# Expert weights of the first layer: one expert per ring slot in 8 KB runs instead of two half experts in 4 KB runs, awaited and released a whole pass at a time

**Trace summary.** The page is one execution under the profiler, slowest core; times in us unless marked ns, Lnnn a source line. Parts: engine busy times, 40 slices in busy tenths (PEclk is TensorE's granted clock), DMA queues, the critical chain, the costliest instruction groups (busy, mean ns, idle before and its releaser), DMA issues.

```text
span 1594.3 us, 22619 instructions
## 1 busy us (share of the span) xinstructions
PE 1334.7 (84%) x9032; PEld 840.3 (53%) x9032; DVE 545.0 (34%) x1195; ACT 406.9 (26%) x626; POOL 68.5 (4%) x140
## 2 busy tenths in 40 slices
PE   6999998999999899998699999999767556556555
PEld 2878996544545554354388999999312112112112
DVE  2427775434223122231364665653301001001001
ACT  3437753111111011111164346353200000000001
POOL 1950000000000000000000000000000000000000
PEclk9999999999999899999899999999887979788878
DMA  9995269799999999999933443546999999999996
GB/s 350 302 310 190 106 211 394 299 385 411 414 413 409 397 407 412 410 413 412 377 123 110 155 159 137 181 161 248 422 413 417 421 414 416 422 415 416 422 415 241
DMA packets 144668, 523.36 MB, mean 328 GB/s; under 512 B 14568, under 2 KB 18816, under 8 KB 119488
## 3 DMA queue, kind: packets, MB, share of 16 engines
q1 hardware_dynamic: 139856, 518.69, 83.1%
q0 software_dynamic: 4576, 2.95, 0.8%
q10 hardware_dynamic: 144, 0.44, 0.1%
HBM read 520.96 MB, written 1.06 MB: 327 GB/s over the span
## 4 chain that ended last, share of the span: by engine, by line
PE 50%; SPq 23%; DMA 18%; DVE 3%; issue 3%; ACT 2%; DVEq 0%; ACTq 0%
PE psum L1939 16%; SPq L642 9%; SPq L575 7%; DMA ring<-in_w_up_e_dram 6%; PE psum L2371 6%; SPq L638 6%; DMA ring<-in_w_exp_up_dram 5%; PE psum L2308 3%; DMA ring<-in_w_exp_down_dram 3%; PE psum L2427 3%; PE psum L2813 2%; PE psum L2171 1%; PE psum L1952 1%; PE psum L2677 1%; PE psum L2297 1%
## 5 line engine op out<-in xcount | busy, mean ns | idle before, releaser
L1939 PE MATMUL psum<-arena_r,ring_r 128*128 128x256 f32 x2400 | 294.3, 283 | 7.3 <-PE psum L1939 2.4
L1939 PEld LDWEIGHTS psum<-arena_r,ring_r 128*128 128x128 f32 x2400 | 286.9, 190 | 14.8 <-issue 10.8
L2371 PE MATMUL psum<-ring,arena 128*32 128x512 f32 (+1 forms) x1152 | 189.5, 632 | 24.0 <-DMA ring<-in_w_up_e_dram 23.2
L1106 DVE TENSOR_TENSOR ring_r<-ring,ring_r 128x1024 fp32r<-128x1024 f32 x140 | 163.1, 1221 | 94.2 <-ACT ring_r L742 93.5
L2813 PE MATMUL psum<-ring,arena 128*32 128x512 f32 x736 | 108.2, 718 | 58.6 <-DMA ring<-in_w_exp_up_dram 52.8
L742 ACT ACTIVATE ring_r<-ring 128x1024 fp32r<-128x1024 f32 x140 | 137.3, 1049 | 53.2 <-DMA ring<-in_w_in_dram 37.5
L2371 PEld LDWEIGHTS psum<-ring,arena 128*32 128x32 f32 (+1 forms) x1152 | 55.1, 126 | 138.8 <-issue 134.5
L2831 PE MATMUL psum<-ring,arena 128*32 128x512 f32 x384 | 65.8, 820 | 56.2 <-DMA ring<-in_w_exp_down_dram 55.2
L2427 PE MATMUL psum<-ring,arena 128*32 128x512 f32 (+1 forms) x576 | 93.6, 615 | 5.5 <-DMA ring<-in_w_down_e_dram 4.6
L2813 PEld LDWEIGHTS psum<-ring,arena 128*32 128x32 f32 x736 | 22.3, 121 | 129.4 <-DMA ring<-in_w_exp_up_dram 82.0
L1878 DVE TENSOR_TENSOR arena<-arena,psum 128x256 f32<-128x256 f32 x16 | 6.7, 422 | 213.9 <-ACT arena L1065 213.9
(11 more groups left out here) (411 smaller groups left out, 1462.5 us busy)
## 6 DMA issues: line engine op xcount, KB each, us to landing
ring<-in_w_gate_e_dram SPq DMA_DIRECT2D x128, 512.0 KB, 12.9
ring<-in_w_up_e_dram SPq DMA_DIRECT2D x128, 512.0 KB, 14.3
ring<-in_w_down_e_dram SPq DMA_DIRECT2D x64, 1024.0 KB, 14.5
ring<-in_w_exp_down_dram SPq DMA_DIRECT2D x96, 512.0 KB, 15.5
ring<-in_w_exp_gate_dram SPq DMA_DIRECT2D x46, 1024.0 KB, 26.1
ring<-in_w_exp_up_dram SPq DMA_DIRECT2D x46, 1024.0 KB, 26.0
ring<-in_w_in_dram SPq DMA_DIRECT2D x19, 2048.0 KB, 9.4
ring<-in_w_ada_dram SPq DMA_DIRECT2D x12, 2048.0 KB, 14.2
```

Of the source, the lines that this page charges most:

```text
L1106: V.tensor_tensor(lo, whole, hi.bitcast(F32), ALU.subtract).then_inc(w_low, 1)
L1939: ins = product(lambda a_, b_, k, first, last: mm(ps[:, t * T:(t + 1) * T], a_[:, k, c], b_[:, k, :], start=first, stop=last), w, x, None ...
L2371: ins = mm(psum[c, 5, :], xg1[:, k, P * j + width * b:P * j + width * (b + 1)], gate(e, k), start=(k == 0), stop=(k == KT - 1))
```

**Starting point.**

- median of 3 runs: 1598.01 us (1596.33 to 1598.91)
- the profiled execution, device time: 1596.14 us
- its span, first to last instruction: 1594.3 us
- PE busy: 1334.7 us (84%)
- VectorE busy: 545.0 us (34%)
- ScalarE busy: 406.9 us (26%)
- moved by DMA: 523.36 MB, 328 GB/s in the mean
- DMA packets: 144,668, of which 119,488 under 8 KB
- DMAs of gate (first layer): 128 of 512 KB, 12.9 us from issue to landing
- DMAs of up (first layer): 128 of 512 KB, 14.3 us
- DMAs of down (first layer): 64 of 1024 KB, 14.5 us

**Reference program.**

```python
def swiglu(x, w_gate, w_up, w_down):
    return (jax.nn.silu(x @ w_gate) * (x @ w_up)) @ w_down

    def body(acc, bidx):
        rows = lax.dynamic_slice_in_dim(tok_buf, bidx * MOE_ROW_BLOCK, MOE_ROW_BLOCK)
        wr = lax.dynamic_slice_in_dim(w_buf, bidx * MOE_ROW_BLOCK, MOE_ROW_BLOCK)
        e = blk_expert[bidx]
        ye = swiglu(xt[rows], w_gate_e[e], w_up_e[e], w_down_e[e]) * wr[:, None]
        return acc.at[rows].add(ye.astype(acc.dtype)), None
```

**Change tried.** A gate and up slot now holds all of gate and all of up of one expert: two DMAs of 1 MB with runs of 8 KB per partition. A pass therefore needs all of its gate and up slots before its first matmul: it waits for all of them at the start, and it counts all of them as used after the last k. The number of slots, their size and order in the ring, the bytes moved and the matmuls are the same.

```diff
-DMAS = [_n for _g in GATES + [4] for _n in [4] * _g + [2] * (_g // 2)]
+DMAS = [_n for _g in GATES + [4] for _n in [2] * (_g + _g // 2)]
...
-            def gate_up(m, e0, e1, k, i=0):
+            def gate_up(m, e, i=0):
...
-                dst = ring[:, (NA + c) % RING, :].rearrange("p (e g k) -> p e g k", e=2, g=2)
-                for j, e in enumerate((e0, e1)):
-                    for g, w in enumerate(("w_gate_e", "w_up_e")):
-                        src = a[w][0, e].rearrange("(p k) f -> p (k f)", p=P)
-                        sp.dma_start(dst[:, j, g], src[:, k * FF1:(k + KT // 2) * FF1]).then_inc(done, 16)
+                dst = ring[:, (NA + c) % RING, :].rearrange("p (g k) -> p g k", g=2)
+                for g, w in enumerate(("w_gate_e", "w_up_e")):
+                    sp.dma_start(dst[:, g], a[w][0, e].rearrange("(p k) f -> p (k f)", p=P)).then_inc(done, 16)
...
-                gate_up(m, e[0], e[1], 0, i)
-                gate_up(m + 1, e[0], e[1], KT // 2, i)
+                gate_up(m, e[0], i)
+                gate_up(m + 1, e[1], i)
...
-                    gate_up(m + j, e[j % 2 * 2], e[j % 2 * 2 + 1], j // 2 * KT // 2, i)
+                    gate_up(m + j, e[j], i)
...
-                held = lambda s: ring[:, (NA + m + s) % RING, :].rearrange("p (e g k f) -> p e g k f", e=2, g=2, f=FF1)
-                gate = lambda e, k: held(e // 2 + gu // 2 * (k // 4))[:, e % 2, :, k % 4, :]
+                gate = lambda e, k: ring[:, (NA + m + e) % RING, :].rearrange("p (g k f) -> p g k f", g=2, k=KT)[:, :, k, :]
...
-                for s in range(gu // 2):
+                for s in range(gu):
                     arrived_moe1(pe, m + s, turn_i)
...
-                    if k == KT // 2:
-                        for s in range(gu // 2, gu):
-                            arrived_moe1(pe, m + s, turn_i)
...
-                    if k % 4 == 3:
-                        ins.then_inc(used_a, gu // 2)
+                ins.then_inc(used_a, gu)
```

**Estimate beforehand.** DMA transfers were taken to set the first expert layer's pace, with PE having slack. Standstills of 15.0 us minus 6.9 for longer runs, plus about 1 at the end, gave +9: 1607 us against 1598.0, range 1594 to 1617.

**Outcome.** About level: a run takes 0.37% more time than it did.

The changed kernel takes 1604.26 us in the median, the kernel before 1597.24 us in the runs beside it (13 of each). The ratio is 1.0037, 95% interval 1.0024 to 1.0051: 3.8 to 8.1 us slower, 5.9 in the middle (the medians lie 7.0 apart). One of the 13 executions of the changed kernel was in a slow state (2324.11 us at a mean clock of 0.696); it is in the median and left out of the ratio, and every other execution in this document was fast. The profiled execution took 1602.8 us.

The account below looks back on a forecast made before the run.

Parts of the forecast that it names:

- part 3: First expert layer: a quad gives back nothing until its end, so DMA stands still six times, 15.0 us in all.
- What is left of down at T: Queued down loads that still keep DMA busy after a quad's last up landing: taken as 8 us.
- T: Landing of a quad's last up load in the first expert layer, before the change 413.96 us in the first round.
- g: PE's time for a quad's gate and up after T: 8.9 us after a wait, 7.1 in the second quad.
- Restart: DMA starting again after a quad's release: 0.2 us from release to issue, then 1.7 us of full rate lost.
- Waits: PE in the changed kernel: one wait of about 5 us before a quad's first matmul, none in its middle.
- part 1: Gate and up loads in 8 KB runs: a slot takes 4.97 us instead of 5.13, 6.9 us gained in all.
- The parts priced at nothing: Halving 256 DMA issues to 128, and the first six passes before the first T: neither gain nor loss.
- DMA never runs dry: Rival: down slots last until new loads flow, so only the run gain is left: -7, 1591 us; chance 0.12.
- The clock holds: Rival: gate and up of quads stay at 7.1 us and the two parts cancel, 1597 us; chance 0.15.
- Heavy restarts: Rival: 229 GB/s after every standstill, low clock throughout gate and up: +16 to +25, 1614 to 1623 us; chance 0.10.
- The runs bring nothing: Rival: the first layer's 409 GB/s comes from random experts, not run length: +16, 1614 us; chance 0.05.

Follow-up runs that it names:

- experiment 3: Against the kernel before: slot holds gate, then up, of two experts in 8 KB runs, halves awaited and released in turn: 1588.24 us, 0.9947; again 1588.99, 0.9934.
- Experiment 6: Changed kernel with eight groups of idle matmuls in quads of rounds 2 to 6: ahead of the release 1635.61 us, 1.0237; behind it 1607.11 us, 1.0057.
- Experiment 7: Changed kernel with idle matmuls in the wait before a quad's gate and up: 9 groups 1613.59 us, 1.0093; 4 groups 1593.2 us, 0.9970.
- 4 KB twin: The two-expert gate-then-up slot kernel with 8 KB runs, but each matrix loaded by two DMAs of 4 KB runs: 1597.03 us, 0.9985 of the kernel before.
- experiments 4: Changed kernel, each matrix fetched by two DMAs of 4 KB runs, one after the other into the same slot: 1618.02 us, 1.0126 of the kernel before.
- experiment 1: Kernel before with 4 KB runs and half experts kept, but all gate and up slots awaited at a pass's start and released at its end: 1628.96 us, 1.0200.
- experiment 5: Kernel before, 4 KB halves awaited in turn, but all slots given back only after the last gate and up matmul: 1610.58 us, 1.0074.
- experiment 2: The change made to the kernel before in pair passes only: 1597.18 us, 0.9992; in quad passes only: 1619.42 us, 1.0133.

**Why the prediction was right, step by step.**

**The outcome.** Forecast 1607.0 in 1594 to 1617; measured 1604.26. Against the kernel before it was to be +9, and is +5.9 by the ratio.

**The cost, part 3, was right in mechanism and size.** The forecast was five standstills of 2.8 us and one of 1.0, 15.0 in all, and about 1 us at the end. The profile after shows 2.2, 1.4, 2.8, 3.3, 2.9 and 2.6, together 15.2, the share over the whole stretch some 14, and experiment 3 gives 16.5 for wait and release together. Its terms:
- *What is left of down at T*: 8 us. Experiment 6 measures 7.9 (plus 0.1 us up to the stretch's start).
- *g*: 8.9 us after a wait, 7.1 in the second quad. Measured 8.77 and 7.07 there (9.20 in the fourth, 9.83 after the last quad's 8.20 us). Experiment 7 takes the low clock away and gets 7.07 everywhere.
- *Each us ahead of the release counts, and behind it PE has slack*: experiment 6, 32 us against 3, where the slack was smaller than the work put behind.
- *Restart*: release to issue 0.2 us, as put; 86 GB/s in the first 2 us and full rate then, 1.6 us lost, where I had 1.7.
- *Waits*: one ahead of the quad's first matmul, none in its middle. I had about 5 us; they are 3.0 to 4.5 and, in the last quad, 8.20. There the forecast of the tail was too kind: down starts at 791.57, 12.7 us after T, where I had 11.3 (and 10.0 before).

**The gain, part 1, was the term of the sum that was mis-sized.** The step: "A slot of 2.097 MB takes 4.97 us instead of 5.13", over the loads of five rounds and the last quad, 6.9 us. In the two profiles the changed kernel needs 4.5 us more from the first quad to the last, of which the dips alone make 15.2; so it gained 10.7 us there, 3.8 more than forecast, and this is what the forecast of +9 had too much. Measured alone, without a standstill, the run length is worth 8.2 us (experiment 3, 4 to 12, so by itself not apart from 6.9). The step took the 409 GB/s of before as the rate of 4 KB runs and 422 as that of 8 KB, and left open whether the mixed stretch would rise by more; it went from 409 to 419 and 421, where my account of the round meant 415: the gain falls on the whole stretch and not on the gate and up slots alone. Another 2.4 us come with the rearrangement of the 4 KB twin, where whole matrices are fetched one after the other as in the changed kernel, not the halves of four; which part of it makes them is not shown. (The kernel before has a few slow stretches at a full DMA share, 301 GB/s from 526 to 528 us, and the 4 KB twin has none.) So the changed kernel has a gain of up to 10.6 us where I had 6.9, and a cost of 16.5 where I had 15.0 and 1: 5.9 in place of 9. That these two add up to the measured difference is so by the way they were found; the check is that 16.5 agrees with the 15.2 of the dips and what the layer's end adds, 1.7 us in the profiles (19.4 us from the last quad's first matmul behind T to the last scatter, 17.7 before).

**A step that was missing.** I priced run length and release as a sum of independent terms. They are not. Run length is worth 8.2 us where the engines never stand still and 14 to 26 where they do (experiments 4 and 1). A restart with 4 KB runs that needs 6 us or so to reach full rate is a part of that; experiment 5 shows slow transfers away from any standstill too, and how the loss divides is not shown. For this change it did not matter, for its restarts have 8 KB runs, and I had priced those from the second layer's 8 KB restart. But it made me miss three expectations. The evidence was in the earlier trace rows: 229 GB/s after 290.79, at a share of 0.79, were 4 KB runs, beside 193 at a share of 0.66 in the shorter stretch of 8 KB ones. I had used the contrast only to choose a row.

**The parts priced at nothing** held nearly, as far as can be read: the 128 fewer issues show in no term, and T of the first quad (its wait ends at 415.89) is 1.2 us earlier than in the profile of before once the 3.0 us later start of that execution's layer (289.92 against 286.94) is taken off.

**The rivals.** *DMA never runs dry* fell: six dips. *The clock holds* fell in the change (8.77 us after waits of 3.0 us and more), and experiment 7 makes it come true: its price, six times 1.0 us of standstill, is what was measured (6.2), while its total, 1597, was too high by the part of the gain that I had missed (1593.2). *Heavy restarts* fell for 8 KB runs and is true of 4 KB ones: 1619 and 1629 us where the restart has those. *The runs bring nothing* fell: 8.2 us. What the Trainium skill (Perfetto Trace Analysis, DMA Optimizations) says, that throughput can improve dramatically from 2 KB to 4 or 8 KB, no run here tests from 2 KB; from 4 to 8 KB it is 2% in steady state, which is not dramatic. Beside standstills the gap is wider. Its rule on blocks of matmuls that start cold after a wait for DMA (TensorE: Matmul & The Clock Gate, HAM oscillation) the trace agrees with: 8.77 us after waits of 3.0 to 4.5 us, against 7.07 to 7.09 after waits of 0.6 to 1.5.

**What stays open.** Why 4 KB runs restart slowly, why they are slow at times without a standstill once slots are given back late (experiment 5), and why it is worse where first and second halves of the rows lie in different slots, is not settled; no run here separates them from the number of DMAs in flight at the restart. The pair passes alone (experiment 2) are not resolved from nothing.

**What to carry to other kernels.**

When a ring is bound by DMA and its runs are long (8 KB here), price each wait and each release by one interval: from the last landing that a pass waits for to the release of its first slot, less what is still queued behind that landing. With 4 KB runs this rule was too kind: it gives next to nothing for experiment 5, which cost 12 us. Bigger transfers that make a pass hold more slots for longer lengthen this interval, and in a pass that owns the whole ring all of it beyond the queue is lost; longer runs can be had without it by splitting a slot along another axis (gate of two experts, then up), which gave 0.993 to 0.995 here. And matmuls right ahead of a release were where the engine's clock mattered here: idle matmuls of 3.64 us in waits of some 4.4 us paid 11 us, and 7.93 us of them, which outlast the wait, took 20 us away again.

**What was not expected of the hardware.**

- **4 KB runs can be slow with busy engines.** After a standstill, loads of 4 KB runs moved 125, 236, 289 and then 410 GB/s in stretches of 2 us from the issue on (experiment 1), with the engines at a share of 0.87 and 0.91 in the second and third; 8 KB runs 86 and then 414. Without a standstill ahead, 4 KB loads fell to 294 GB/s at a share of 0.99 (experiment 5) and to 301 at 1.02 (the kernel before); the twin kernel of experiment 3 has none of this, and there the two lengths differ by 2% (413 against 421).
- **An fp32 matmul stands twice in these rows.** The four groups of four idle matmuls are x32 in 3.64 us: 0.23 us a matmul of 128x512, not 0.11. I had read the x as the number of matmuls and so sized the groups of experiment 6 and of the first kernel of experiment 7 at half.
- **The granted clock in a wait.** In the kernel before it was 0.50 inside the wait of 5.43 us; in the changed kernel the wait of 4.44 us shows 1.00 and the four us behind it 0.59:

```profile
542.00:545.00 3.00, 0.02 (x4) 0.05 (x5) 0.88 (x4) 0.00 (x0) 0.00 (x0) 1.00 1.03 429
545.00:549.00 4.00, 4.00 (x24) 1.37 (x28) 0.00 (x0) 0.00 (x0) 0.00 (x0) 0.59 1.00 418
```

So the low level (1.2 GHz) began here only once the matmuls were back, and all of it fell on them; a wait of 3.0 us was enough for 8.77 instead of 7.1 us.
